# The first feed-forward's opening by halves of the tokens, with its first weights in two pieces

### Which function is being tuned?

```python
def rms_norm(x, g):
    x32 = x.astype(jnp.float32)
    y = x32 * lax.rsqrt(jnp.mean(x32 * x32, axis=-1, keepdims=True) + EPS) * g.astype(jnp.float32)
    return y.astype(x.dtype)

def swiglu(h, w_in, w_out):
    gate, up = jnp.split(h @ w_in, 2, axis=-1)
    return (jax.nn.silu(gate) * up) @ w_out

# first block: x + 0.5 * swiglu(rms_norm(x, ffn1_norm), ffn1_w_in, ffn1_w_out), D_FF = 2816
# second block: mod = silu(c) @ mod_w + mod_b, six panels of 1024 columns for each layer
```

### What was edited?

The first norm becomes a `FirstNorm`, a `HalfNorm` whose two halves of 256 tokens are staged one after the other. x is asked for as two tiles, then the first weights in two pieces (features 0 to 511, then 512 to 1023), then the other two tiles and the second weights. The first pair runs by halves: first all features for tokens 0 to 255, then for tokens 256 to 511. ScalarE splits the second weights before the last two evictions of the second half, and puts silu on `c_row` after them. The constants move from before the second pair to behind it, on TensorE and on VectorE, and VectorE's wait for `c_row` moves to before the split of the second weights. The rows of the constants lie elsewhere, so that the first pairs' results do not overwrite them. The instructions of GpSimd are not touched.

```diff
@@ -169,8 +169,9 @@
         act_u = take("act_u", [P, 2, SEQ], at=work + 8 * HALF * SEQ + 8 * SEQ)
         mod_w_more = take("mod_w_more", [P, 2, MOD], at=work + 8 * HALF * SEQ + 16 * SEQ)
 
-        rows = take("rows", [P, 5, P], at=work)
-        pos_rows = take("pos_rows", [CMP_LEN, 2, 2, DH], at=work + 4096)
+        rows_at = work + 8 * HALF * SEQ - 8192
+        rows = take("rows", [P, 5, P], at=rows_at)
+        pos_rows = take("pos_rows", [CMP_LEN, 2, 2, DH], at=rows_at + 4096)
         bucket_bias = take("bucket_bias", [16, BUCKETS], at=row_at)
         rel_bias_2 = take("rel_bias_2", [16, 2 * MAX_REL_2 + 1], at=row_at + 128)
         first_rows = take("first_rows", [KT, P], at=work + 12288)
@@ -497,10 +498,6 @@
             dve.tensor_scalar(gain[:, 0:1], column("q_norm_a"), -DH ** -0.5, None, ALU.mult)
             dve.tensor_scalar(gain[:, 1:2], column("q_norm_b"), -DH ** -0.5, None, ALU.mult).then_inc(prep, 1)
 
-        def first_tiles_dve(dve):
-            constants_dve(dve)
-            dve.wait_ge(cond_done, 1)
-
         def strips_store(pool):
             pool.wait_ge(strips, 1)
             pool.dma_start(strips_dram[0:16, :], strip_1[:, :]).then_inc(strip_out, 16)
@@ -695,9 +692,6 @@
                 for t in range(half, KT):
                     if free:
                         free(pe, (t + self.first) % KT)
-                    if self.n == 0 and t == KT - 1:
-                        for _ in range(BUSY):
-                            pe.matmul(self.banks[t][:, 0:P], lhsT=ident[:, :], rhs=ident[:, :], start=True, stop=True)
                     for s in range(TOK):
                         ins = one(s, t)
                     ins.then_inc(n_T, 1)
@@ -820,6 +814,45 @@
                 self.half_dve(dve, 1, range(KT))
 
 
+        class FirstNorm(HalfNorm):
+
+
+            def half_pe(self, pe, h):
+                super().half_pe(pe, h)
+                if h == 0:
+                    for _ in range(BUSY):
+                        pe.matmul(bank[0][:, 0:P], lhsT=ident[:, :], rhs=ident[:, :], start=True, stop=True)
+
+            def open_act(self, act, piece, second):
+
+                for s in range(2):
+                    self.stats_act(act, s)
+                act.wait_ge(cols_done, 1)
+                self.half_act(act, 0, (0, 1))
+                piece(act, 0)
+                self.half_act(act, 0, (2, 3))
+                piece(act, 1)
+                self.half_act(act, 0, range(4, KT))
+                for s in range(2, TOK):
+                    self.stats_act(act, s)
+                self.half_act(act, 1, range(KT - 2))
+                second(act)
+                self.half_act(act, 1, (KT - 2, KT - 1))
+
+            def open_dve(self, dve, piece):
+                dve.wait_ge(cols_done, 1)
+                for s in range(2):
+                    self.scale_dve(dve, s)
+                self.half_dve(dve, 0, (0, 1))
+                piece(dve, 0)
+                self.half_dve(dve, 0, (2, 3))
+                piece(dve, 1)
+                self.half_dve(dve, 0, range(4, KT))
+                for s in range(2, TOK):
+                    self.scale_dve(dve, s)
+                self.half_dve(dve, 1, range(KT))
+
+        first_w_in, first_hi, first_lo = [sem("first_w_in0"), sem("first_w_in1")], sem("first_hi"), sem("first_lo")
         g_done, sg_done, full_done, hid_hi_done = (sem("ffn_gate"), sem("ffn_silu"), sem("ffn_full"), sem("ffn_hid_hi"))
         pair_free = [sem("ffn_pair_free0"), sem("ffn_pair_free1")]
         conv_y, conv_done = sem("conv_y"), sem("conv_done")
@@ -876,6 +909,27 @@
             def pair_sp(self, sp, h, i, u):
                 load(sp, self.pair_c(h, i, u), self.slot(u), [2, KT, P],
                      self.w_in[:, :, :, bass.ds(HALF * P * h + 2 * P * i + P * u, P)])
+
+            def first_piece(self, tile, n):
+                k = KT // 2 * P
+                return tile[:, self.slot(0), :].rearrange("p (g k) -> p g k", g=2)[:, :, n * k:(n + 1) * k]
+
+            def first_piece_sp(self, sp, n):
+                for g in range(2):
+                    dst = self.first_piece(raw, n)[:, g, :].rearrange("p (t c) -> p t c", c=P)
+                    landed_ = raw_landed[self.slot(0)] if n and g else first_w_in[n]
+                    sp.dma_start(dst, self.w_in[:, g, KT // 2 * n:KT // 2 * (n + 1), 0:P]).then_inc(landed_, 16)
+
+            def first_piece_act(self, act, n):
+                act.wait_ge(first_w_in[n], (32, 16)[n])
+                if n:
+                    act.wait_ge(raw_landed[self.slot(0)], landed(self.c0))
+                act.activation(self.first_piece(w_hi, n), self.first_piece(raw, n), ACT.Copy).then_inc((first_hi, hi_done)[n], 1)
+
+            def first_piece_dve(self, dve, n):
+                dve.wait_ge(*((first_hi, 1), (hi_done, self.c0 - 1))[n])
+                dve.tensor_tensor(out=self.first_piece(w_lo, n), in0=self.first_piece(raw, n),
+                                  in1=self.first_piece(w_hi, n).bitcast(f32), op=ALU.subtract).then_inc((first_lo, lo_done)[n], 1)
 
             def sp(self, sp, first_loaded=False):
                 def half(h, done=0):
@@ -915,10 +969,15 @@
 
                 def by_halves():
 
-                    pe.wait_ge(lo_done, self.pair_c(0, 0, 0) + 1)
+                    if self.n:
+                        pe.wait_ge(lo_done, self.pair_c(0, 0, 0) + 1)
+                    else:
+                        pe.wait_ge(first_lo, 1)
                     pe.wait_ge(pair_free[0], EVEN * 2 * self.n + 1)
                     for part in range(2):
                         for kt in range(KT):
+                            if self.n == 0 and part == 0 and kt == KT // 2:
+                                pe.wait_ge(lo_done, self.pair_c(0, 0, 0) + 1)
                             if part == 0 and kt == KT - 1:
                                 self.norm.half_pe(pe, 1)
                             self.norm.part(pe, kt, part)
@@ -935,9 +994,9 @@
                             by_halves()
                         else:
                             pair(h, 0, 0)
+                        pair(h, 0, 1)
                         if between:
                             between(pe)
-                        pair(h, 0, 1)
                     with pe.Fori(1 if first else 0, PAIRS2) as i:
                         for u in range(2):
                             pair(h, i, u)
@@ -1120,8 +1179,9 @@
 
                 def half(h, first=None, later=None):
                     if first:
-                        one(h, 0, 0, first)
-                        one(h, 0, 1)
+                        dve.wait_ge(cond_done, 1)
+                        one(h, 0, 0)
+                        one(h, 0, 1, first)
                     with dve.Fori(1 if first else 0, PAIRS2 - 1) as i:
                         for u in range(2):
                             one(h, i, u)
@@ -2970,7 +3030,7 @@
         def modulated_norm(n, ready, first=0, again=False, **how):
             return Norm(ready, gain[:, KT * (n % 4) + 8:KT * (n % 4) + 16], mod_part(MODULATED[n][2]), first, again, **how)
 
-        norm_ffn1 = Norm(lambda s: [(x_in[s], 16)], column("ffn1_norm", KT))
+        norm_ffn1 = FirstNorm(lambda s: [(x_in[s], 16)], column("ffn1_norm", KT))
         ffn1 = Ffn(A["ffn1_w_in"][0], A["ffn1_w_out"][0], norm_ffn1, mods="pairs")
         norm_mix = ffn1.follow = HalfNorm(ffn1.x_ready, column("mix_norm", KT), None, 2 * [range(4)])
         proj = Projection(A["w_mix_in"][0], norm_mix)
@@ -3066,10 +3126,17 @@
         @block.sync
         def _(sp):
             first_load(sp)
-            for s in range(TOK):
+            def x_load(s):
                 sp.dma_start(x[:, s, :], A["x"][0, s * P:(s + 1) * P, :]).then_inc(x_in[s], 16)
-            for u in range(2):
-                ffn1.pair_sp(sp, 0, 0, u)
+
+            x_load(0)
+            x_load(1)
+            sp.wait_ge(lo_done, 2)
+            for n in range(2):
+                ffn1.first_piece_sp(sp, n)
+            x_load(2)
+            x_load(3)
+            ffn1.pair_sp(sp, 0, 0, 1)
             constants_load(sp)
             ffn1.sp(sp, True)
             proj.sp(sp)
@@ -3123,7 +3190,7 @@
         @block.scalar
         def _(act):
             root_table(act)
-            norm_ffn1.act(act, (cols_done, 1), lambda act: split_hi(act, 2, 0, landed(2)))
+            norm_ffn1.open_act(act, ffn1.first_piece_act, ffn1.second_split)
             c_row_act(act)
             ffn1.act(act, proj.second_split)
             proj.act(act)
@@ -3143,9 +3210,8 @@
         @block.vector
         def _(dve):
             first_dve(dve)
-            dve.wait_ge(cols_done, 1)
-            norm_ffn1.dve(dve, 0, lambda dve: split_lo(dve, 2, 0))
-            ffn1.dve(dve, first_tiles_dve, strips_dve)
+            norm_ffn1.open_dve(dve, ffn1.first_piece_dve)
+            ffn1.dve(dve, constants_dve, strips_dve)
             proj.dve(dve)
```

(2 more changed lines are left out.)

### What did one profiled run look like?

One profiled execution on the slowest core, in us unless ns is written; L12 is line 12 of the kernel. 1 busy time (PEld: TensorE's weight loads), 2 busy tenths in 40 slices (PEclk: granted clock), 3 DMA queues, 4 the chain that ended last, 5 costly groups with the idle time before them and its releaser, 6 DMA issues.

```text
span 2210.2 us, 30750 instructions
## 1 busy us (share of the span) xinstructions
PE 2163.9 (98%) x11621; PEld 1806.6 (82%) x11621; DVE 1272.2 (58%) x2134; ACT 894.1 (40%) x1486; POOL 267.5 (12%) x445
## 2 busy tenths in 40 slices
PE   8999999998999999999999999999999999999998
PEld 6888888877888888888878888888888888888887
DVE  5764773557743364366347666456577756655654
ACT  4222223456642222225238544234364746332343
POOL 2210220035400020010018000000000530000000
PEclk9999999999999999999999999999999999999999
DMA  8964993231033274264331332332323213323332
GB/s 267 292 201 127 317 304 109 85 98 40 30 115 107 75 257 151 79 224 161 100 104 49 91 95 81 118 96 76 105 70 98 80 55 84 91 86 105 96 94 96
DMA packets 260708, 271.20 MB, mean 123 GB/s; under 512 B 9302, under 2 KB 202477, under 8 KB 260605
## 3 DMA queue, kind: packets, MB, share of 16 engines
q1 hardware_dynamic: 238877, 191.19, 29.3%
q0 software_dynamic: 21728, 78.63, 10.3%
HBM read 264.93 MB, written 12.72 MB: 126 GB/s over the span
## 4 chain that ended last, share of the span: by engine, by line
PE 83%; DVE 6%; ACT 5%; DMA 2%; issue 2%; POOL 1%; SPq 0%; DVEq 0%; POOLq 0%; ACTq 0%
PE bank L345 15%; PE bank L347 15%; PE bank L346 15%; PE bank L351 11%; PE bank L353 11%; PE bank L352 11%; PE bank L1832 2%; PE bank L1857 2%; PE bank L1810 2%; DVE w_lo L328 1%; ACT probs L1906 1%; ACT w_hi L324 1%; DVE probs L1974 1%; DMA raw<-in_ffn_w_in_dram 1%; POOL probs L2032 1%
## 5 line engine op out<-in xcount | busy, mean ns | idle before, releaser
L345 PE MATMUL bank<-xT_hi,w_hi 128*128 128x512 f32 (+1 forms) x1616 | 617.3, 382 | 5.1 <-DVE xT_lo L789 2.3
L346 PE MATMUL bank<-xT_lo,w_hi 128*128 128x512 f32 (+1 forms) x1616 | 615.2, 381 | 0.0
L347 PE MATMUL bank<-xT_hi,w_lo 128*128 128x512 f32 (+1 forms) x1616 | 615.1, 381 | 0.0
L328 DVE TENSOR_TENSOR w_lo<-raw,w_hi 128x2048 fp32r<-128x2048 f32 (+2 forms) x200 | 410.9, 2055 | 321.8 <-ACT w_hi L324 319.9
L324 ACT ACTIVATE w_hi<-raw 128x2048 fp32r<-128x2048 f32 (+3 forms) x201 | 345.8, 1721 | 459.2 <-PE bank L353 400.9
L345 PEld LDWEIGHTS bank<-xT_hi,w_hi 128*128 128x128 f32 x1616 | 303.0, 188 | 67.0 <-DVE xT_lo L789 3.3
L347 PEld LDWEIGHTS bank<-xT_hi,w_lo 128*128 128x128 f32 x1616 | 303.1, 188 | 58.7
L346 PEld LDWEIGHTS bank<-xT_lo,w_hi 128*128 128x128 f32 x1616 | 303.1, 188 | 58.2
L351 PE MATMUL bank<-w_hi,hid_hi 128*128 128x512 f32 x704 | 274.1, 389 | 0.0
L353 PE MATMUL bank<-w_hi,hid_lo 128*128 128x512 f32 x704 | 273.9, 389 | 0.0
L352 PE MATMUL bank<-w_lo,hid_hi 128*128 128x512 f32 x704 | 273.9, 389 | 0.0
(11 more groups left out here) (333 smaller groups left out, 2727.7 us busy)
## 6 DMA issues: line engine op xcount, KB each, us to landing
raw<-in_ffn_w_in_dram SPq DMA_DIRECT2D x40, 1024.0 KB, 6.1
raw<-in_f_win_dram SPq DMA_DIRECT2D x40, 1024.0 KB, 6.0
mod_w<-in_mod_w_dram POOLq DMA_DIRECT2D x48, 512.0 KB, 5.3
mod_w_more<-in_mod_w_dram POOLq DMA_DIRECT2D x48, 512.0 KB, 5.9
raw<-in_ffn_w_out_dram SPq DMA_DIRECT2D x24, 768.0 KB, 4.5
raw<-in_f_wout_dram SPq DMA_DIRECT2D x24, 768.0 KB, 4.5
raw<-in_a_wqkv_dram SPq DMA_DIRECT2D x12, 1024.0 KB, 5.1
skewed_strips<-bias_strips POOLq DMA_DIRECT2D x32, 320.0 KB, 6.7
```

The lines of the kernel that those rows point to most:

```text
L328: dve.tensor_tensor(out=w_lo[:, slot, :n], in0=raw[:, slot, :n], in1=w_hi[:, slot, :n].bitcast(f32), op=ALU.subtract).then_inc(lo_done, 1)
L345: pe.matmul(o, lhsT=w[0], rhs=xs[0], start=first, stop=False)
L346: pe.matmul(o, lhsT=w[0], rhs=xs[1], start=False, stop=False)
L347: return pe.matmul(o, lhsT=w[1], rhs=xs[0], start=False, stop=last)
```

### How long did it take before?

| | us |
|---|---|
| time, median of 3 runs | 2212.73 (2209.44 to 2213.5) |
| the profiled execution: its time | 2211.7 |
| the profiled execution: its span | 2210.2 |
| TensorE matmuls busy | 2163.9 (98%) |
| TensorE weight loads busy (they overlap the matmuls) | 1806.6 (82%) |
| VectorE busy | 1272.2 (58%) |
| ScalarE busy | 894.1 (40%) |
| GpSimd busy | 267.5 (12%) |

### Did it help?

The kernel needs nearly the same time, 0.17% more.

The changed kernel takes 2215.86 us, the median of 20 runs (2213.15 to 2218.67); the kernel before takes 2212.25 us in the same comparison, also of 20 runs (2209.13 to 2216.17). The ratio is 1.0017, with a 95% interval from 1.0012 to 1.0023. The change costs 3.6 us.

A forecast was written before the change was run, and what follows sets the result against it. TensorE bounds the kernel, busy 2163.9 of 2210.2 us. Second pair at 32.8 plus 0.78 for constants is like 33.6 against 31.20, 2.4 us lost, shifting all behind it: 2215.0 us, 8 times in 10 between 2211.0 and 2219.0.

The forecast's parts named there:

- the earlier start of TensorE would end in a wait: First pair: TensorE starts at about 13 us, not 19.26, then waits because the second pair needs its `w_lo`.
- the landing of the second weights: Opening: second weights ended a wait at 25.19 us before; time kept, as bytes asked for ahead are the same.
- late weights: Opening: weights that land later would be paid in full, so the risk leans to slower; no size given.
- chain of split, two evictions, table load and `c_row`: ScalarE before the second pair: 1.92 us, two of 0.557, 1.28 and 1.06, ending at 30.5; then VectorE's `w_lo`, 2.29, to 32.8.
- the constants' 0.78 us: TensorE's constants, moved behind the second pair: 0.78 us still paid, like a start at 33.6 against 31.20.
- Its sum: Opening: second pair at 32.8 plus constants is like a start at 33.6 against 31.20: 2.4 us lost.
- the class that it held likeliest: Whole kernel: time within 0.2% of the kernel before, chance 0.67; slower by over 0.2% 0.27, faster 0.06.
- TensorE running the halves slower: First pair: a TensorE that stops and starts in the halves may run them slower; no size given.
- The strongest way to the other side: Opening: second weights some 5 us earlier, evictions overlapping better, second pair at about 28.5; kernel takes 2210.8 us.

The follow-up runs named there:

- four variants: Changed kernel with VectorE's `c_row` wait after `w_lo` (2213.32 us), ScalarE's split after the last evictions (2215.71), both (2211.91), or constants back before the second pair (2215.02).
- the two waits put right: Changed kernel with ScalarE's split of the second weights after the last evictions and VectorE's `c_row` wait after `w_lo`: 2211.91 us, ratio 0.9997.

### Why was the prediction right, and what it mis-sized?

The main cause: the second pair's low weights stood behind silu on `c_row`. In the changed kernel VectorE waits for `c_row` before it makes `w_lo`; ScalarE gets to `c_row` only after it has split the second weights and evicted the last two tiles. TensorE, which starts the first weights 6.0 us earlier (13.23 against 19.26 us), ends up waiting 2.94 us for `w_lo`, and the second pair starts at 32.49 us where it had started at 31.20 with the constants already paid. The third pair, which comes after the constants in both kernels, starts at 44.40 against 42.16 us. With the wait for `c_row` alone put behind `w_lo`, the third pair started 1.82 us earlier and the ratio to the kernel before fell from 1.0017 to 1.0004; with the split put behind the last evictions as well it was 0.9997.

Point by point:

- The prediction said that the earlier start of TensorE would end in a wait. It did: 1.28 us for the last two evictions and 2.94 us for `w_lo`.
- It kept the landing of the second weights at 25.19 us, because the bytes asked for ahead of them are the same. Measured: 24.91, in the one execution that was profiled. That it came out so well is partly luck, as this time varies: in profiled executions of four variants that ask for the same transfers in the same order, the weights landed at 25.10, 26.47, 26.98 and 27.62 us. The prediction named late weights as a risk and put no time on them. The kernel before has some 1.8 us of room for them (its `w_lo` ended at 29.4, and the pair was due at 31.2); the changed one has none.
- It had the chain of split, two evictions, table load and `c_row` end at 30.5, and `w_lo` at 32.8. Measured: 30.1 and 32.4. The second pair was forecast for 32.8 and came at 32.49.
- It counted the constants' 0.78 us as still paid, behind the second pair. The trace has them there, from 43.52 to 44.40. Put back ahead of the pair they lie inside the wait, and the ratio was 1.0009 against 1.0017, with intervals that overlap.
- Its sum was 2.4 us. The trace of the opening shows 2.24 us at the third pair. The timed runs show 3.6, or 2.7 to 5.1 by the interval of the ratio. So the chain was sized rightly and the whole was sized some 1.2 us too low; with a forecast of 2215.0 us the measured 2215.86 lies inside the range given, 2211.0 to 2219.0, and the slowdown of 0.17% just inside the class that it held likeliest, within 0.2%.
- It named two things that could make the loss larger: TensorE running the halves slower as it stops and starts, and weights that land late. The halves alone did not do it: matmuls of 256 columns followed each other every 0.12 us from 13.5 us on, at the full granted clock, and with TensorE's work left as it is and one wait moved most of the loss was gone. Late weights did, in some executions: with the two waits put right and the weights landing at 27.62 us, TensorE stopped for 3.98 us and was then granted 0.50 of its clock, 1.2 GHz, and the second pair with the constants took 14.8 us in place of 11.9. That is 2.9 us, on top of the wait itself.
- Whether executions like this make up the missing 1.2 us of the changed kernel is likely and not shown. Its one profiled execution had the weights at 24.91 us and the full clock in the opening, and it was the fastest of its 20 runs. The variants point the same way: the execution with the weights at 25.10 us was the fastest of its 11 runs, those with 26.47 and 26.98 were the slowest of theirs and the one with 27.62 the second slowest, and in these three the third pair started at 47.85, 47.29 and 46.70 us. The mean granted clock agrees: 0.99575 over the 20 runs of the changed kernel against 0.99652 over 54 runs of the kernel before, 0.0008 less, which is an estimated 1.7 us of 2212. Against it stands that with GpSimd's 2 MB held back until the second weights had landed the ratio was 1.0007, with an interval that overlaps, and the runs spread no less; and no trace shows where the clock was low in the slower runs of the changed kernel.
- The strongest way to the other side, in the prediction, was weights that land some 5 us earlier, with the evictions overlapping better and the second pair at 28.5 us. With GpSimd's 2 MB held back the weights were in by 20.49 us, over 4 us earlier, and that moved the second pair by 1.0 us only, to 31.48, because `c_row` and the evictions still stood in front. The weights first, the split behind the evictions and the wait for `c_row` behind `w_lo` together gave 29.35 and a ratio of 0.9996: the most that any order tried here gave, 0.92 us at the third pair of 6.0 us of earlier start.

Where the earlier start went, then: the first pair starts 6.0 us earlier and ends only 0.9 us earlier (29.55 against 30.42 us), as the second half's transposes (2.2 us) and TensorE's stops (0.5, 0.3 and 1.28 us) now lie inside it. Behind it the second pair's weights came in at 24.9 us or later, and from there a split of 1.9 us and a low part of 2.3 us are needed before the pair can start. The earliest start in any run was 29.35, and 41.24 for the third pair with the constants, against 42.16 before. In the two runs with the weights in some 4 us earlier ScalarE still came to the split only behind evictions, at 23.90 and 25.07 us; a split ahead of all the second half's evictions was not tried.

### What carries over to other kernels?

An earlier start is worth only what the next thing that gates the engine lets through, so trace the second unit of work, with its weights, its splits and every semaphore ahead of them, before you rework the first. When work is moved earlier, check what the in-order engines now have in front of the operand that is needed next: here a wait on a row that this operand does not use cost 1.82 of the 2.24 us lost at the third pair. Weights that land with some slack in one order may land with none in another, and then their variation from run to run, and a clock that falls after a long stop, are paid in full. And see where the profiled execution lies among the timed runs: here the trace of the fastest run shows 2.24 us of loss where the medians differ by 3.6.

### What did the runs show of the hardware that was not expected?

TensorE's granted clock fell to 0.50, 1.2 GHz, after stops of 3.98 and 5.19 us, and in the run with the constants put back it fell after a stop of 3.17 us, 1.5 us into the matmuls that followed; after stops of 1.28 to 2.94 us it stayed at 1.00. At 0.50, matmuls of 512 columns follow each other every 0.43 us, at 1.00 every 0.23. After the stop of 3.98 us the second pair began at 31.91 us at 0.50, and the matmul at 38.05 us is the first faster one. The Trainium skill, "TensorE: Matmul & The Clock Gate", section "What's actually happening", says that idleness takes the array from 2.4 GHz to 1.2 and activity brings it back; the traces agree, with the 0.43 and the 0.23 us.

The same transfer, in kernels that ask for the same bytes in the same order, landed between 24.9 and 27.6 us. With the 2 MB that another engine had asked for held back, it landed by 20.49. The Trainium skill, "DMA: Bandwidth & Descriptors", section "Issuing engines are not separate DMA queues", says that transfers run on the same 16 DMA engines and interleave whichever engine started them; this pair of runs agrees, with these two times.
